# Pages 0 to 7 of the latent cache gathered and split earlier, and half pages set among small matmuls, in a hybrid decoder step

**Profiler page.** One profiled execution on the slowest core, in us unless ns is written; L12 is line 12 of the kernel. 1 busy time (PEld: TensorE's weight loads), 2 busy tenths in 40 slices (PEclk: granted clock), 3 DMA queues, 4 the chain that ended last, 5 costly groups with the idle time before them and its releaser, 6 DMA issues.

```text
span 332.0 us, 4484 instructions; the slowest of 8 cores (329.4 to 332.0 us)
## 1 busy us (share of the span) xinstructions
PE 304.3 (92%) x1766; PEld 216.8 (65%) x1766; DVE 219.1 (66%) x252; ACT 210.4 (63%) x304; POOL 43.2 (13%) x54
## 2 busy tenths in 40 slices
PE   0899999999999999789879988899999999999992
PEld 0688899888888344589666846555556668555550
DVE  0660349961568725723676769687998897996774
ACT  2656589432786664736874575869587667984471
POOL 0000140000013345313354301000000000000000
PEclk9999999999999999959999999999999999999998
DMA  6999995899898999999966776799999999999101
GB/s 155 327 319 288 288 318 210 177 147 246 221 320 239 155 172 271 226 251 269 296 220 233 256 244 231 224 351 317 322 354 320 339 341 337 346 335 342 67 0 34
DMA packets 14805, 83.88 MB, mean 253 GB/s; under 512 B 2487, under 2 KB 2500, under 8 KB 7232
## 3 DMA queue, kind: packets, MB, share of 16 engines
q1 hardware_dynamic: 12528, 78.14, 77.2%
q0 software_dynamic: 1968, 5.16, 6.1%
q10 hardware_dynamic: 288, 0.28, 0.7%
HBM read 82.95 MB, written 9.01 MB: 277 GB/s over the span
## 4 chain that ended last, share of the span: by engine, by line
PE 65%; DVE 12%; ACT 7%; DMA 7%; SPq 5%; issue 4%; DVEq 0%; ACTq 0%
PE ps L803 16%; PE ps L805 15%; PE ps L804 15%; DMA ring<-in_wst 7%; PE ps L934 4%; PE ps L793 3%; DVE ringLo L1334 3%; PE ps L1035 2%; PE ps L1037 2%; PE ps L1036 2%; ACT ringHi L486 2%; ACT moreHi L486 1%; SPq L415 1%; SPq L412 1%; PE ps L902 1%
## 5 line engine op out<-in xcount | busy, mean ns | idle before, releaser
L1334 DVE TENSOR_TENSOR ringLo<-ring,ringHi 128x2048 fp32r<-128x2048 f32 (+2 forms) x27 | 58.2, 2158 | 23.5 <-ACT ringHi L486 23.5
L803 PE MATMUL ps<-ringHi,xHi 128*128 128x512 f32 (+2 forms) x144 | 52.8, 367 | 10.8 <-DVE ringLo L1363 9.7
L486 ACT ACTIVATE ringHi<-ring 128x2048 fp32r<-128x2048 f32 (+2 forms) x27 | 48.7, 1808 | 15.3 <-PE ps L805 10.2
L804 PE MATMUL ps<-ringHi,xLo 128*128 128x512 f32 (+2 forms) x144 | 52.4, 364 | 0.0
L805 PE MATMUL ps<-ringLo,xHi 128*128 128x512 f32 (+2 forms) x144 | 52.2, 363 | 0.0
L803 PEld LDWEIGHTS ps<-ringHi,xHi 128*128 128x128 f32 x144 | 27.7, 192 | 15.3 <-DVE ringLo L1363 9.7
L805 PEld LDWEIGHTS ps<-ringLo,xHi 128*128 128x128 f32 x144 | 27.7, 192 | 4.0
L804 PEld LDWEIGHTS ps<-ringHi,xLo 128*128 128x128 f32 x144 | 27.7, 192 | 3.9
L1334 DVE TENSOR_TENSOR ringLo<-ring,moreHi 128x2048 fp32r<-128x2048 f32 x12 | 27.4, 2286 | 3.3 <-ACT moreHi L486 3.3
L805 PE MATMUL ps<-ringLo,fHi 128*68 128x512 f32 (+1 forms) x68 | 25.9, 380 | 0.0
L1334 DVE TENSOR_TENSOR moreLo<-more,ringHi 128x2048 fp32r<-128x2048 f32 x10 | 22.6, 2286 | 4.1 <-ACT ringHi L486 4.1
(11 more groups left out here) (324 smaller groups left out, 612.9 us busy)
## 6 DMA issues: line engine op xcount, KB each, us to landing
ring<-in_wst SPq DMA_DIRECT2D x34, 1024.0 KB, 9.7
more<-in_wst SPq DMA_DIRECT2D x14, 1024.0 KB, 9.0
out_o_ck<-in_ck SPq DMA_DIRECT2D x4, 1022.0 KB, 18.4
out_o_cv<-in_cv SPq DMA_DIRECT2D x4, 1022.0 KB, 20.8
ring<-in_wst SPq DMA_DIRECT2D x5, 768.0 KB, 7.0
xt<-in_xtok SPq DMA_DIRECT2D x4, 512.0 KB, 20.4
xRaw<-in_xT SPq DMA_DIRECT2D x3, 640.0 KB, 13.2
ring<-in_wst SPq DMA_DIRECT2D x2, 896.0 KB, 7.2
```

What stands on the lines that cost most here:

```text
L486: act.activation(high(name, 0, n), raw(name, 0, n), ACT.Copy).then_inc(w_hi, 1)
L803: mm(out, hi, wpart(name, 0, c0, n), start=first, stop=False)
L804: mm(out, lo, wpart(name, 0, c0, n), start=False, stop=False)
L1334: v.tensor_tensor(low(name, 0, n), raw(name, 0, n), high(name, 0, n).bitcast(F32), ALU.subtract).then_inc(w_lo, 1)
```

**Starting point.**

| | before |
|---|---|
| median of three runs | 332.64 us (332.56 to 333.2) |
| profiled execution, its own time | 333.77 us |
| its span on the slowest core | 332.0 us (cores: 329.4 to 332.0) |
| TensorE busy | 304.3 us, 92% |
| VectorE busy | 219.1 us, 66% |
| ScalarE busy | 210.4 us, 63% |
| moved by DMA | 83.88 MB, mean 253 GB/s |
| chain that ended last | PE 65%, DVE 12%, ACT 7%, DMA 7%, SPq 5%, issue 4% |

**Computes.**

```python
a = rmsnorm(h, g_attn)
cq, ckv, kr, qs, ks, vs = split(a @ w_in)
q = rmsnorm(cq, g_qa) @ w_qb                 # 8 heads: 64 nope + 32 rope
kv = rmsnorm(ckv, g_kva) @ w_kvb             # 8 heads: 64 k_nope + 64 v
k_nope = rmsnorm(kv[..., :64], g_kn)
# sample rows: the same for the gathered cache
lat = concat([cache_latent[page_table], lat_new]); kr = concat([cache_krope[page_table], kr_new])
o_a = softmax((q_nope @ k_nope + q_rope @ kr) * 96 ** -0.5) @ v
o_b = merge over (window, dilation) in (128,1), (512,4), (2048,16) of softmax(qs @ ks * 64 ** -0.5) @ vs
h = h + concat([rmsnorm(o_a, g_oa), rmsnorm(o_b, g_ob)]) @ w_o
f = rmsnorm(h, g_ffn)
h = h + (silu(f @ w_gate) * (f @ w_up)) @ w_down
y = h + sigmoid(rmsnorm(h, g_ple) @ w_ple_gate + b) * (p @ w_ple_proj)
# also out: the new latent, rotary-key and window rows, and the shifted window buffers (o_ck, o_cv)
```

**Patch.** It puts `pt0` ahead of `wkv` in the order of the pieces, with gates two to eight units earlier, and splits it ahead of the fourth softmax (unit 3). The first halves of pages 0 to 2 go among the small matmuls before page 0. The splits of `pt1`, `wo2` and `wo3` become two halves each, at set pages. Some copies move within the queue, `knSq` moves to another place, and steps of ScalarE and VectorE change places.

```diff
-PIECES += [("wkv", 2048, False)] + [(f"ck{i}", 2 * NW * P, False) for i in range(2)] + [("wkt", 1024, False)]
-PIECES += [(f"pt{i}", 2048, True) for i in range(2)]
+PIECES += [("pt0", 2048, True), ("wkv", 2048, False)] + [(f"ck{i}", 2 * NW * P, False) for i in range(2)] + [("wkt", 1024, False)]
+PIECES += [("pt1", 2048, True)]
 PIECES += [(f"cv{i}", 4 * 512 - 512 * i, False) for i in range(2)] + [(f"wo{i}", 2048, True) for i in (2, 3, 0, 1)]
-GATES = {"pt0": (None, "kT3", "va0", "va1", "va2", "va3", "kn0", "kn1"), "pt1": ("ex2", "S2", "kn2", "kn3", "qx", "qA1", "sw0", "sw1"),
+GATES = {"pt0": (None, "kT1", "qb1", "kT3", "va0", "va1", "va2", "va3"), "pt1": ("ex2", "S2", "kn2", "kn3", "qx", "qA1", "sw0", "sw1"),
-COPIES = {"qs0": 3, "wkt": 3, "cv0": 1, "cv1": 1}
+COPIES = {"qs0": 4, "wkt": 1, "cv0": 1, "g0_0": 1, "u0_0": 1}
+AHEAD = 3
+LATER = ("pt1", "wo2", "wo3")
+HI_STEPS = (3, 4, 6, 7, 9, 11)
+LO_STEPS = (4, 5, 7, 8, 10, 11)
-UNITS += ["kn0", "kn1", "T1", "ex0", "ex2", "S2", "kn2", "kn3", "qx", "T2", "S3", "qA0", "qA1", "sw0", "sw1"]
-UNITS += ["qa", "rp0", "rp1", "rp2", "rp3", "nw", "T3"]
+UNITS += ["kn0", "kn1", "T1", "ex0", "ex2", "S2", "kn2", "qx", "kn3", "T2", "S3", "qA0", "qA1", "pa0", "sw0", "sw1"]
+UNITS += ["pa1", "qa", "pa2", "rp0", "rp1", "rp2", "rp3", "nw", "T3"]
...
 # ScalarE
+            def hi_first(name):
+                wait_piece(act, name)
+                wait_used(act, hi_after[name])
+                act.activation(high(name, 0, PIECE // 2), raw(name, 0, PIECE // 2), ACT.Copy)
+            def hi_second(name):
+                next(weights)
+                act.activation(high(name, PIECE // 2, PIECE // 2), raw(name, PIECE // 2, PIECE // 2), ACT.Copy).then_inc(w_hi, 1)
...
-            latent_keys((2, 3))
+            latent_keys((2,))
+            next_hi()
             wait_full(act, "qx")
...
+            latent_keys((3,))
             turned(2)
-            exp(3)
-            act.wait_ge(sums, summed("kn"))
-            rms_root("kn", nkn[:, :], nkn[:, :], NOPE)
             for i in range(2):
                 wait_full(act, f"qA{i}")
...
-            next_hi()
+            first_half(0)
+            exp(3)
             for i, n in enumerate((512, NW * P - 512)):
                 wait_full(act, f"sw{i}")
...
+            first_half(1)
             wait_full(act, "qa")
...
+            act.wait_ge(sums, summed("kn"))
+            rms_root("kn", nkn[:, :], nkn[:, :], NOPE)
+            first_half(2)
...
-                if i in (4, 7, 9):
-                    next_hi()
+                if i in HI_STEPS:
+                    (hi_first, hi_second)[HI_STEPS.index(i) % 2](LATER[HI_STEPS.index(i) // 2])
                 if i == 6:
                     exp(4)
...
 # TensorE
             scores(3)
...
+            pe.wait_ge(wk_lo, 1)
+            wait_weights("pt0")
+            page_half(0, 0)
             values(2)
...
+            page_half(1, 0)
             wait_piece(pe, "wkt")
...
+            page_half(2, 0)
             pe.wait_ge(kr_in, 64)
...
             def page(i):
+                if i >= AHEAD:
+                    page_half(i, 0)
+                page_half(i, 1)
...
 # VectorE
             probs(2)
+            next_lo()
+            masked(3)
+            probs(3)
             for t in range(NT):
                 wait_evacuated(v, f"kn{t}")
...
-                if i in (4, 7, 10):
-                    next_lo()
+                if i == 7:
+                    less_greatest(1)
+                if i in LO_STEPS:
+                    lo_half(LATER[LO_STEPS.index(i) // 2], LO_STEPS.index(i) % 2)
```

More of the change, by code:

```diff
@@ L110 @@
 for i in range(NPG):
-    UNITS += [f"pa{i}", f"pb{i}"] + PAGE_STEPS.get(i, [])
+    UNITS += ([f"pa{i}"] if i >= AHEAD else []) + [f"pb{i}"] + PAGE_STEPS.get(i, [])
 UNITS += ["pan", "pbn", "S6", "S7", "sB", "woB0", "mT0", "mB0", "oAl", "T6", "den0", "T7", "oAT", "sA", "wo0", "wo1", "fT0", "g0", "fT1", "u0"]
@@ L191, in build @@
         hidLo = at("hidLo", [P, DFF // P, RQ], o_kS, F32R)
-        knSq = at("knSq", [P, NT, W], o_kS)
+        knSq = at("knSq", [P, NT, W], o_x + 2048 * 4)
         OnB = at("OnB", [P, W], o_kS + 3 * W * 4)
@@ L639, in _, with first_half @@
                                ACT.Copy).then_inc(free[bank(f"qA{i}")], 1)
-            next_hi()
+            def first_half(i):
+                rows = NEW if i == NPG else slice(0, P)
+                a = "pan" if i == NPG else f"pa{i}"
+                if i >= 3:
+                    act.wait_ge(pg_sum, i - 2)
+                wait_full(act, a)
+                act.activation(sqPage[rows, i % 3, 0:272], B(a)[rows, 0:272], ACT.Square).then_inc(free[bank(a)], 1)
+            first_half(0)
+            exp(3)
             for i, n in enumerate((512, NW * P - 512)):
@@ L655, in page @@
                 rows = NEW if i == NPG else slice(0, P)
[L656 to L660, removed]
+                b = "pbn" if i == NPG else f"pb{i}"
+                if i >= AHEAD:
+                    first_half(i)
                 wait_full(act, b)
@@ L963, in _ @@
             scores(2)
-            decompress("kn", (2, 3))
+            decompress("kn", (2,))
             values(1)
@@ L973, in _ @@
             end("qx", turn(b[:, 8 * HQ:9 * HQ], QR4[:, :, :].rearrange("p a r -> p (a r)")))
+            decompress("kn", (3,))
             turned(2)
@@ L980, in _, with page_half @@
                 end(f"qA{i}", ins)
+            def page_half(i, z):
+                unit = "ab"[z]
+                unit = f"p{unit}n" if i == NPG else f"p{unit}{i}"
+                rows = slice(0, RQ if i == NPG else P)
+                name = f"pt{i // 8}"
+                dst = begin(unit)[rows, 0:272]
+                w = slice(z * 272, (z + 1) * 272)
+                for c in range(KC):
+                    if i == NPG:
+                        hi, lo = lTnHi[:, c, :], lTnLo[:, c, :]
+                    else:
+                        k = (i % 8) * 256 + c * P
+                        hi, lo = high(name, k, P), low(name, k, P)
+                    mm(dst, hi, wkHi[:, c, w], start=(c == 0), stop=False)
+                    mm(dst, hi, wkLo[:, c, w], start=False, stop=False)
+                    ins = mm(dst, lo, wkHi[:, c, w], start=False, stop=(c == KC - 1))
+                end(unit, ins)
+            pe.wait_ge(wk_lo, 1)
+            wait_weights("pt0")
+            page_half(0, 0)
             values(2)
@@ L1101, in out_squares @@
                 end(unit, ins)
-            pe.wait_ge(wk_lo, 1)
             wait_evacuated(pe, "qa")
             for i in range(NPG):
-                if i % 8 == 0:
-                    wait_weights(f"pt{i // 8}")
+                if i == 8:
+                    wait_weights("pt1")
                 page(i)
@@ L1335, in next_lo, with lo_half @@
                                     ALU.subtract).then_inc(w_lo, 1)
+            def lo_half(name, z):
+                c0 = z * PIECE // 2
+                if z == 0:
+                    v.wait_ge(w_hi, WEIGHTS.index(name) + 1)
+                ins = v.tensor_tensor(low(name, c0, PIECE // 2), raw(name, c0, PIECE // 2), high(name, c0, PIECE // 2).bitcast(F32), ALU.subtract)
+                if z == 1:
+                    next(weights)
+                    ins.then_inc(w_lo, 1)
             def recip_of(name, x):
@@ L1503, in _ @@
             square_sums("kn", nkn[:, :], knSq[:, :, :].rearrange("p t (h d) -> p (t h) d", d=NOPE))
-            masked(3)
-            probs(3)
+            v.wait_ge(qa_hi, 1)
+            v.tensor_tensor(wkLo[:, :, 512:], B("qa")[:, 0:KC * HQ].rearrange("p (c n) -> p c n", c=KC), wkHi[:, :, 512:].bitcast(F32),
+                            ALU.subtract).then_inc(free[bank("qa")], 1)
             recip_of("kn", nkn[:, :])
@@ L1508, in _ @@
                 v.tensor_tensor(kA[:, t, :, 0:NOPE], kA[:, t, :, 0:NOPE], spread(nkn[:, t * H:(t + 1) * H], NOPE), ALU.mult).then_inc(kn_n, 1)
-            next_lo()
-            v.wait_ge(qa_hi, 1)
-            v.tensor_tensor(wkLo[:, :, 512:], B("qa")[:, 0:KC * HQ].rearrange("p (c n) -> p c n", c=KC), wkHi[:, :, 512:].bitcast(F32),
-                            ALU.subtract).then_inc(free[bank("qa")], 1)
             wait_full(v, "nw")
@@ L1603, in _ @@
                     greatest(1)
+                if i == 4:
+                    diagonal(1)
                 if i == 5:
-                    diagonal(1)
                     masked(4)
-                if i in (4, 7, 10):
-                    next_lo()
+                if i == 7:
+                    less_greatest(1)
+                if i in LO_STEPS:
+                    lo_half(LATER[LO_STEPS.index(i) // 2], LO_STEPS.index(i) % 2)
                 if i == 6:
                     probs(4)
-                if i == 8:
-                    less_greatest(1)
                 if i == 9:
```

**Effect.** Slower: a run takes 7.2% more time than it did.

The median rose from 332.6 to 356.19 us (354.59 to 359.28); the ratio is 1.0718, with a 95% interval of 1.0643 to 1.0794. The profiled execution took 354.59 us, with spans from 341.6 to 352.8 us on the eight cores.

A forecast was written before the change was run, and what follows sets the result against it. TensorE was taken to bound the kernel where the change acts. T4 coming 10 us later, 2 or 3 us of slow clock and about 3 us regained made it roughly 9 us slower: 341 us, range 333.5 to 350.

The forecast's parts named there:

- The gain of about 5 us from filled gaps: Before page 0: 1.95 + 0.87 us of TensorE waits and at most 3.4 us of slow clock go, about 5 us.
- cv0, cv1 and wo2 stand behind page 7, and first ScalarE and then TensorE stop for wo2: SyncE's queue waits for pb7; ScalarE stops until near 175 us, TensorE from near 163 to about 178; T4 loses 10 us.
- Page 7 ... should now end near 160: End of page 7, which frees pt0's slot for cv0: near 160 us, against 165.9 us before.
- 3.9 MB, which at 312 GB/s takes 12.6 us, with landing and contention some 15 us: After page 7, cv0, a copy, cv1 and wo2 move in some 15 us, so wo2 lands near 175 us.
- From the landing of wo2 to T4: wo2 lands near 175 us; T4, which needs ScalarE's exponential of S4, follows at about 178 us.
- The time from T4 to the end: From T4 at about 178 us to the forecast time of 341 us, with slow clock and vanished later waits included.
- 2 or 3 us of slow clock: After TensorE's gap ahead of T4, the path loses another 2 or 3 us to a slow clock.
- some 3 us of later waits that disappear: Later than the gap ahead of T4, the path gets back about 3 us from waits that disappear.

**Why the direction was right and the size was not.**

The main cause is the ring slot of cv0, a piece that stands ahead of wo2 in SyncE's queue. With pt0 ahead of wkv, cv0 waits for the last use of pt0 (the second half of page 7), and since SyncE's queue is in order, wo2 goes out only at 163.9 to 166.5 us on the cores that set the time. ScalarE, which splits wo2 ahead of an exponential that TensorE's step T4 needs, waits 15.3 to 21.4 us for it, and TensorE 16.2 to 22.3 us. Giving cv0 back the slot that wkv frees, and with it the pieces behind cv0 their former slots, took the time from 356.19 to 334.23 us.

- **The gain of about 5 us from filled gaps: right.** From the first latent value product to the end of page 7 the kernel after is 3.9 to 5.7 us shorter on the eight cores, and its granted clock from 140 to 150 us is 1.00 on six of them and 0.83 and 0.91 on two, where it had been 0.66 to 0.86. With the slot put back and one copy taken from ahead of the weights, the whole kernel took 328.82 us, 4.0 us below the kernel before. The slowest core of that run kept a wait of 1.12 us and a granted clock of 0.66.
- **cv0, cv1 and wo2 stand behind page 7, and first ScalarE and then TensorE stop for wo2: right.** The queue waited 53.9 us and issued cv0 at 162.25 us on core 4. The order of the pieces alone, put into the kernel before, raised its time from 332.78 to 363.41 us.
- **"Page 7 ... should now end near 160": 2 to 4.5 us too early for the cores that set the time.** On cores 0, 2 and 6 it ended at 157.6 to 158.3 us, sooner than forecast; on core 4 it was 162.2 us, on the other four 162.4 to 164.5. The prediction put no price on the copy that the change adds ahead of the weights. Five cores waited 2.0 to 3.3 us for late weights near 97 us. With that copy moved back, on top of the slot put back, the wait was gone on all cores and the time fell from 334.23 to 328.82 us.
- **"3.9 MB, which at 312 GB/s takes 12.6 us, with landing and contention some 15 us": the term that failed most.** From the issue of cv0 to the split of wo2 it was 14.2 to 15.4 us on the three early cores, as forecast, but 18.7 to 20.4 us on the other five, which set the time; 3.9 MB in 20.3 us is 192 GB/s. The 312 GB/s fits loads alone, with all eight cores at it: in the kernel before, each moved 298 to 331 GB/s from 160 to 170 us, the stretch that the figure was read from. The burst has a copy between cv0 and cv1, which reads and writes memory and is counted once (the profile of the whole kernel counts 83.88 MB moved, but 82.95 MB read and 9.01 MB written). With the copy in it the eight cores averaged 256 GB/s from 165 to 175 us, with the copy moved away 314; the wait for wo2 fell by 4 to 5 us, and the time to 351.50 us. What holds the late cores 3 to 6 us longer than the early ones was not isolated. The early ones had 392 to 411 GB/s from 160 to 165 us, while the others were still at 26 to 121, and the late ones shared their whole burst.
- **From the landing of wo2 to T4: 3 us forecast, 3.95 us measured.** A table load of 1.28 us stands ahead of the exponential there.
- **The time from T4 to the end: 163 us forecast (178 to 341), 166.3 us measured on core 4**, against 164.7 us before. The forecast set 2 or 3 us of slow clock against some 3 us of later waits that disappear; how the two came out singly was not measured. On cores 1, 3 and 7 the time was 163.6 to 164.2 us, on core 2 it was 171.7. On core 4 TensorE stood still from 164.2 us, and its granted clock fell to 0.50, the lower level of 1.2 GHz, where it stayed from 168 to 190 us, in the gap and for the first 3.5 us of work behind it. The Trainium skill, "TensorE: Matmul & The Clock Gate", section "What's actually happening", says that the clock follows how busy the engine has recently been; the trace agrees, with 0.50 in and after the gap and 1.00 again from 192 us.

On core 4 the four misses are 2.2 + 5.3 + 0.95 + 3.3 = 11.8 us, which takes 341 us to its span of 352.8 us. The median of all executions lies 3.4 us above that span: 1.8 us of it is time outside the span in the profiled execution, and the rest is that the other executions were slower.

**What to carry to other kernels.**

A change in the order of buffers in a ring moves every later buffer to another slot: for each one, write down whose last use frees it, and follow the queue from there. In an in-order queue the price of one late slot is paid by what stands behind it (here wo2, which has a buffer of its own: it went out at 142 to 151 us with the slot put back, and at 159 to 167 us in the whole change). So a transfer whose buffer comes free early should stand ahead of one that waits longer. Price a burst by what all cores move at once, and count a copy from memory to memory as more than its bytes: here a copy of 1022 KB held the landing of wo2 up by 4 to 5 us, where loads of 1024 KB landed 2.6 to 3.3 us apart. A copy put ahead of weights is not free either: the one added here cost some 5 us.

**What the runs showed of the hardware.**

Four loads issued within two microseconds landed one after the other, in the order of issue. The DMA issues of the kernel after, 155 to 200 us on core 4 (KB each, us from issue to landing):

```profile
wo2Raw<-in_wst SPq DMA_DIRECT2D x1, 1024.0 KB, 18.7
wo3Raw<-in_wst SPq DMA_DIRECT2D x1, 1024.0 KB, 21.4
wo0Raw<-in_wst SPq DMA_DIRECT2D x1, 1024.0 KB, 23.4
wo1Raw<-in_wst SPq DMA_DIRECT2D x1, 1024.0 KB, 25.7
```

With issues 0.5 to 0.6 us apart, each lands 2.6 to 3.3 us after the one ahead, some 320 to 410 GB/s, where the stretch from 170 to 180 us, in which the copy's burst was under way, shows 219 GB/s at a DMA share of 1.00. The Trainium skill, "DMA: Bandwidth & Descriptors", section "Queues, rings and completion order", says that a DMA engine takes descriptors in the order of its ring, though a later one may finish its write first. The four landings here kept the order.

Cores that run the same program came apart: five cores of the kernel after waited 2.0 to 3.3 us for weights near 97 us and reached the end of page 7 at 162.2 to 164.5 us, where the other three were there at 157.6 to 158.3 us. The late five took 3 to 6 us longer from the issue of cv0 to the split of wo2 than the early three, and the spans came to lie between 341.6 and 352.8 us.
